# One product over 128 stacked rows for the sample states of an RWKV-7 recurrence

### What is the reference?

```python
def step(S, inp):
    r_t, w_t, k_t, v_t, a_t, b_t = inp
    sa = jnp.einsum('bhij,bhj->bhi', S, a_t)
    S = S * w_t[:, :, None, :] + sa[..., None] * b_t[:, :, None, :] + v_t[..., None] * k_t[:, :, None, :]
    return S, jnp.einsum('bhij,bhj->bhi', S, r_t)

S_T, ys = lax.scan(step, wkv_prev.astype(jnp.float32), xs)
```

### Which lines change?

`um` and `vm` become the lower and upper 64 partitions of one tile `uv`. The keys are stacked alike: the transpose of the `nat_k` stream starts 64 tokens earlier, so that the sample's rows come out on partitions 64 to 127, and both copies write one half of `nat_b`. The two products of a head become one product over 128 partitions.

```diff
@@ -2016,7 +2016,8 @@
             b = banks[0]
             if what == "nat":
                 for m in range(3):
-                    x = AR[:, m, i, 0] if k == 0 else sT[:, 3 * (k - 1) + m, i * P:(i + 1) * P]
+                    t0 = i * P - (NS if (i, k) == (NPT_, 2) else 0)
+                    x = AR[:, m, i, 0] if k == 0 else sT[:, 3 * (k - 1) + m, t0:t0 + P]
                     last = pe.transpose(b[:, m * P:(m + 1) * P], x, ident)
                 return last
             if what in ("NQ", "MP"):
@@ -2200,6 +2201,9 @@
                                          b[:, 0:3 * HD].rearrange("p (m t) -> p m t", m=3))
                 elif what == "AP":
                     ins = nc.scalar.copy(z.wu[:, 3:6], b[:, 0:3 * P].rearrange("p (h w) -> p h w", h=3))
+                elif (i, what) == (NPT_, "nat") and k in (1, 2):
+                    half = slice(NS * (k - 1), NS * k)
+                    ins = nc.scalar.copy(z.nat_b[half], b[half, 0:AW])
                 elif what == "nat" and k:
                     ins = nc.scalar.copy((z.nat_b, z.nat_k, z.nat_v)[k - 1], b[:, 0:AW])
                 else:
@@ -2241,9 +2245,10 @@
         zs = strands[i8 % 2]
         SL = sT[:, 3:5, 0:768].rearrange("p a (q c) -> p a q c", q=2)
         s0 = [sT[:, m, 0:512] for m in range(3)]
-        um, vm = ([work[0:NS, loop_base + 1024 * (3 * a + m):][:, 0:1024].rearrange("p (f b v) -> p f b v", f=2, b=NB)
-                   for m in range(3)] for a in range(2))
-        assert loop_base + 6 * 1024 <= WORK
+        uv = [work[:, loop_base + 1024 * m:loop_base + 1024 * (m + 1)].rearrange("p (f b v) -> p f b v", f=2, b=NB)
+              for m in range(3)]
+        um, vm = ([x[a * NS:(a + 1) * NS] for x in uv] for a in range(2))
+        nat_bk = zs.nat_b
         hss_out = sT[0:64, 7, 512:896]
         wt, ut = (sT[:, 5 + a, 512:896].rearrange("p (m t) -> p m t", m=3) for a in range(2))
         s_sl, st_t, st_cp, st_dec, sm_in, sm_mm, sm_act, sm_dve, sm_vm, sm_new = (
@@ -2332,12 +2337,8 @@
                         pair_taken(pe, (3, m))
                         pe.wait_ge(sm_vm, m + 1)
                         for f, (h, r) in enumerate(two):
-                            pe.matmul(b[r, :], zs.nat_b[0:NS, h * HD:(h + 1) * HD],
-                                      um[m][:, f].rearrange("p b v -> p (b v)"), start=True, stop=False,
-                                      skip_group_check=True)
-                        for f, (h, r) in enumerate(two):
-                            last = pe.matmul(b[r, :], zs.nat_k[0:NS, h * HD:(h + 1) * HD],
-                                             vm[m][:, f].rearrange("p b v -> p (b v)"), start=False, stop=True,
+                            last = pe.matmul(b[r, :], nat_bk[:, h * HD:(h + 1) * HD],
+                                             uv[m][:, f].rearrange("p b v -> p (b v)"), start=True, stop=True,
                                              skip_group_check=True)
                     elif what == "states":
                         pe.wait_ge(sm_new, m + 1)
```

### What did one profiled run look like?

How to read it: one execution, slowest core, us unless ns; L and a number is a source line. 1 busy time by engine, 2 the same in 40 slices (tenths; PEclk the granted TensorE clock), 3 DMA queues, 4 the chain that set the end, 5 groups by cost and what they waited for, 6 DMA issues and landing times. The chain is left out here.

```text
span 1878.1 us, 37629 instructions
## 1 busy us (share of the span) xinstructions
PE 1739.3 (93%) x16475; PEld 1565.3 (83%) x16475; DVE 965.3 (51%) x1685; ACT 474.9 (25%) x909; POOL 233.2 (12%) x328
## 2 busy tenths in 40 slices
PE   5999998999889868888889999999999999999997
PEld 5999995566666536777569999999999999999997
DVE  6333224676677566455363465445445455455446
ACT  5222212554322251222253221111111111111113
POOL 1000003233455220001012100000000000000000
PEclk8999998999899967999679999999999999999998
DMA  7211102210577400000231110210210110110113
GB/s 237 61 44 44 48 18 97 57 52 2 183 243 228 155 13 2 3 4 20 54 140 35 46 34 23 68 46 23 64 49 24 57 56 23 56 46 29 51 34 111
DMA packets 135006, 121.14 MB, mean 64 GB/s; under 512 B 16579, under 2 KB 121272, under 8 KB 134315
## 3 DMA queue, kind: packets, MB, share of 16 engines
q1 hardware_dynamic: 123419, 80.03, 14.3%
q0 software_dynamic: 11280, 38.17, 6.4%
q10 hardware_dynamic: 144, 0.52, 0.1%
HBM read 103.79 MB, written 12.56 MB: 62 GB/s over the span
## 5 line engine op out<-in xcount | busy, mean ns | idle before, releaser
L207 PE MATMUL bank<-normed2T_hi,w_hi 128*128 128x384 f32 (+1 forms) x1032 | 337.3, 327 | 0.0
L208 PE MATMUL bank<-normed2T_hi,w_lo 128*128 128x384 f32 (+1 forms) x1032 | 337.0, 327 | 0.0
L209 PE MATMUL bank<-normed2T_lo,w_hi 128*128 128x384 f32 (+1 forms) x1032 | 336.9, 326 | 0.0
L207 PEld LDWEIGHTS bank<-normed2T_hi,w_hi 128*128 128x128 f32 x1032 | 193.8, 188 | 1.6 <-issue 1.6
L209 PEld LDWEIGHTS bank<-normed2T_lo,w_hi 128*128 128x128 f32 x1032 | 193.8, 188 | 0.0
L208 PEld LDWEIGHTS bank<-normed2T_hi,w_lo 128*128 128x128 f32 x1032 | 193.8, 188 | 0.0
L499 DVE TENSOR_TENSOR w_lo<-work,w_hi 128x1024 fp32r<-128x1024 f32 (+1 forms) x112 | 115.3, 1030 | 128.7 <-ACT w_hi L494 128.7
L207 PE MATMUL bank<-inner_hi,w_hi 128*128 128x384 f32 (+1 forms) x480 | 157.9, 329 | 5.8 <-DVE w_lo L499 5.8
L207 PE MATMUL bank<-normedT_hi,w_hi 128*128 128x384 f32 (+3 forms) x480 | 157.7, 329 | 5.3 <-DVE w_lo L499 5.3
L209 PE MATMUL bank<-inner_lo,w_hi 128*128 128x384 f32 (+1 forms) x480 | 157.7, 328 | 0.0
L208 PE MATMUL bank<-normedT_hi,w_lo 128*128 128x384 f32 (+3 forms) x480 | 157.5, 328 | 0.0
(11 more groups left out here) (440 smaller groups left out, 3151.2 us busy)
## 6 DMA issues: line engine op xcount, KB each, us to landing
work<-in_w_up_dram SPq DMA_DIRECT2D x44, 512.0 KB, 3.7
work<-in_w_down_dram SPq DMA_DIRECT2D x40, 256.0 KB, 2.7
work<-in_w_in_dram SPq DMA_DIRECT2D x19, 512.0 KB, 3.7
residualT<-residual_spill SPq DMA_DIRECT2D x1, 4352.0 KB, 13.6
work<-in_x_prompt_dram SPq DMA_DIRECT2D x8, 512.0 KB, 5.8
residual_spill<-rwkv_streamsT SPq DMA_DIRECT2D x8, 512.0 KB, 4.3
work<-in_w_out_dram SPq DMA_DIRECT2D x8, 512.0 KB, 3.6
out_dram<-rwkv_streamsT SPq DMA_DIRECT2D x8, 512.0 KB, 2.6
```

Of the source, the lines that this page charges most:

```text
L207: pe.matmul(out, w[0], x[0], start=first, stop=False)
L208: pe.matmul(out, w[1], x[0], start=False, stop=False)
L209: return pe.matmul(out, w[0], x[1], start=False, stop=last)
```

### How long did it take before?

| what | value |
|---|---|
| time, median of 3 | 1888.14 us |
| profiled execution: its own time, its span | 1879.98 us, 1878.1 us |
| TensorE matmul, busy | 1739.3 us, 93% of the span |
| VectorE, ScalarE, GpSimd busy | 965.3, 474.9, 233.2 us |
| granted TensorE clock, mean | 0.946 |

### What happened to the run time?

Change in run time: -0.56%.

The changed kernel took 1876.86 us (median of 12 runs) against 1887.84 us for the kernel before (12 runs): ratio 0.9944, 95% interval 0.9926 to 0.9962, or 10.6 us less (7.2 to 14.0).

A forecast was written before the change was run, and what follows sets the result against it. TensorE was taken to set the pace where the change acts. Six products saved, 5.3 us, less 1 us for the clock, leave 4.3 us: 1888.1 - 4.3 = 1883.8 us, 8 times in 10 between 1880.5 and 1887.5 us.

The forecast's parts named there:

- A product's time follows its columns, not its rows; six fewer are 5.3 us: Update products of the sample states: six products of 128 rows instead of twelve save 0.88 us each, 5.3 us in all.
- What follows moves forward whole: Behind the products, the transposes, copies and next stage move forward whole; nothing was counted for loads that start sooner.
- The clock can only eat some of the gain; 1 us was taken off for it: Matmuls from 922 to 930 us, behind the products: a later clock rise could lengthen part of 5.82 us; 1 us allowed.
- The strongest way to a slower kernel: the shorter stretch leaves the clock low behind it: Clock at 1.2 GHz through 922 to 930 and 955 to 960 us; ends near 1892 us; chance of slower 0.08.
- The size: Whole kernel: 4.3 us less, from 1888.1 to 1883.8 us; chance 0.6 for faster by over 0.2%.

### Why the kernel became faster, and the prediction's gain was too small

The main cause is the TensorE clock, and not the saved products alone. Where the products filled 128 rows of the array, the granted clock (the share of full speed that TensorE was given) rose from 0.50 to 1.00, the 2.4 GHz level, 6 and 3 us after the first of them in two executions of the change, and 5 us after it with twelve such products. With products of 64 rows it rose only after 13 us (the kernel before), 13 us (twelve products in the new layout) and 14 us (six of them). Four kernels with the stacked layout of the change show in their times what this is worth, two by two: six or twelve products, of 64 or of 128 rows. The times are medians of 12 runs beside 1884.7 us for the kernel before on the same chip; the stretch is one profiled execution, from the first of these products to the end of the next stage (the norm of the recurrence's outputs).

| products | rows | time, us | ratio to before, interval | stretch, us |
|---|---|---|---|---|
| 12 | 64 | 1884.50 | 1.0006 (0.9989 to 1.0024) | 50.28 |
| 6 | 64 | 1882.80 | 0.9994 (0.9980 to 1.0009) | 47.63 |
| 12 | 128 | 1877.89 | 0.9965 (0.9942 to 0.9988) | 42.73 |
| 6 | 128 (the change) | 1878.46 | 0.9967 (0.9953 to 0.9981) | 43.22 |

Filling the rows took 6.6 us off the kernel with twelve products and 4.3 us off the one with six (differences of the medians; 95% intervals from resampling the runs: 2.8 to 12.2 and 0.9 to 8.7). Halving the products took 1.7 us off with 64 rows, which is not clear of the noise (-1.4 to 5.9), and nothing that can be measured with 128. The mean granted clock of the whole execution, over the same 12 runs each, goes with the rows and not with the number of products: 0.9436 (twelve) and 0.9442 (six) with 64 rows, 0.9489 and 0.9477 with 128, and 0.9442 in 35 runs of the kernel before.

Where the time goes can be read from single executions only. The end of the stage, behind the products, took 3.37 to 3.62 us in the three executions with 128 rows and 4.46 to 4.73 us in the three with 64. The norm stage took 31.44, 33.95 and 35.68 us against 35.20, 35.28 and 37.58 us: shorter on average, but the two groups overlap, so its share in the gain is not settled. In the first trace of the change 5.13 of the 7.2 us less stand at the products themselves, at a clock of 0.50 in both; with 64 rows about half of that was paid back behind them. Counted from the stage's first load, 27.7 to 30.4 us before the first product, the four stretches of the table are 78.00, 76.51, 73.17 and 71.95 us, in the same order of kernels.

Point by point:

- *A product's time follows its columns, not its rows; six fewer are 5.3 us.* Right as far as it goes. At the same granted clock of 0.50 the products took 10.44 us before and 5.31 us after, with records of 1.06 us in both.
- *What follows moves forward whole.* This held for the order of the work: behind the products stand the same add, transposes and copies. It did not hold for their durations, which follow the clock.
- *The clock can only eat some of the gain; 1 us was taken off for it.* This is the step that failed, and it had the wrong sign. It took the long stretch of products before the change for what brought the clock up, and so a shorter one for a risk. The trace of before spoke against that: TensorE was busy for all 10.44 us of its 64-row products, and the granted clock stayed at 0.50 to their end. With products of the same length and twice the rows it rose before they, or the transposes behind them, were over. With twelve products of 128 rows the clock averaged 0.66 during the products and 1.00 behind them; with twelve of 64 rows it was 0.50 and 0.70. So the change had nothing to pay for its shorter stretch: the end of the stage took 0.84 us less and not more. The Trainium skill ("TensorE: Matmul & The Clock Gate", section "What's actually happening") says that the gate is set by how busy TensorE has been lately. The trace of before agrees only in part: a busy engine alone did not raise the clock there in 10.44 us.
- *The strongest way to a slower kernel: the shorter stretch leaves the clock low behind it.* This was seen only with half-filled rows, and in part, since that kernel was no slower than the one before (1882.80 against 1884.7 us). With six products of 64 rows the clock was 0.50 for the rest of the stage and 0.59 in the first 5 us of the next. The six products saved 5.12 us, and 2.5 us of it were paid back: 0.2 us in the rest of the stage (4.73 against 4.56 us with twelve products of 64 rows) and 2.3 us in the next (37.58 against 35.28 us). These are single executions, and the next stage of the change itself differed by 1.7 us between two of them.
- *The size.* The forecast of 4.3 us less was too small: the change measured 10.6 us less (7.2 to 14.0) on first timing and 6.2 us less (3.6 to 8.9) when timed again. Two profiled executions of the change give 7.2 and 6.9 us between the first product and the end of the next stage. The two intervals meet between 7.2 and 8.9 us. With the 7.2 us of the first trace in place of 4.3 us the forecast would have been 1880.9 us, just inside its range of 1880.5 to 1887.5 us, so the sign of the clock's term does not account for all of the miss. What the first timing shows beyond that is not explained by any stretch of a trace; single executions of one kernel scatter by some 14 us, in parts that the change does not touch, and no run here tells whether chance is all of it.

How much of the clock's return hangs on the rows and how much on the product's shape as a whole stays open: the width (64 columns of the array) was the same in all four kernels and was not varied. The 64-row products of these kernels used the lower rows alone, and no run tells the number of rows from which rows they are.

### What carries over to other kernels?

Where the granted clock is at its lower level although TensorE is busy, look at how much of the array the products there fill: stacking two short contractions on 128 rows can pay by a clock that is back sooner as well as by the products saved. The other way round, taking time out of a half-filled stretch can in part be paid back by a clock that rises later, so price such a change up to the end of the next stage, not at the products. With executions that scatter by some ten microseconds, compare stretches from mark to mark, and cross the two suspects (how many, how full) before one of them is called the cause.

### What was not expected of the hardware?

TensorE fully busy for 10.44 us with products of 64 rows by 64 columns of the array left the granted clock at 0.50, the 1.2 GHz level. In the kernel before, the clock had even fallen to that level while TensorE was busy without a gap, some 11 us before the first of these products, in a run of short products most of which have 64 rows and 8 columns of moving values. The window is in the form of those above; the clock was 1.00 in the 2 us before it and 0.50 in the 2 us behind it:

```profile
900.00:902.00 2.00, 2.00 (x42) 1.86 (x39) 0.00 (x0) 0.21 (x1) 0.00 (x0) 0.57 0.00 0
```

And doubled work cost nothing that can be measured: with twelve products of 128 rows instead of six, the kernel took 1877.89 against 1878.46 us, since the later products ran at full clock (592 ns a record instead of 1.06 us) and, in the one execution traced, the next stage took 31.44 us instead of the 33.95 and 35.68 us of the two profiled executions with six.
